# Seven gathers for twelve expert lists, and the gate product turned inside the next expert's first product

## The diff under test

Lists that fit side by side in 128 columns share a gather: the lists are put in seven groups, (1), (2), (3), (4, 5), (6, 7), (8, 9), (10, 11, 12), and the fifth list is now the one of the expert ranked 14, so that the sizes fit (each list has a fixed number of slots, from 128 down to 34). A gather of a group is still 32 matmuls of 128 columns. GpSimd makes the one-hot tiles of three groups before the steps begin and of each further group ahead of its use. The products, transposes, evictions and splits of a list work on its slots only, not on 128 rows. The four transposes of the gate product move from behind the next expert's first product into its middle. ScalarE and VectorE follow with another order: the copies of the turned product stand between the two halves of the split of `w2`, and VectorE splits the first half of the next `w1` a step earlier, before the gate product.

```diff
+    LIST_PLACES = (3, 4, 5, 6, 14, 7, 8, 9, 10, 11, 12, 13)
+    GROUPS = ((1,), (2,), (3,), (4, 5), (6, 7), (8, 9), (10, 11, 12))
+    def column_of(i):
+        return sum(slots_of(x) for x in GROUPS[group_of(i)] if x < i)
+    def next_group(i):
+        if listed(i) and i == GROUPS[group_of(i)][-1] and group_of(i) + 2 < len(GROUPS):
+            return group_of(i) + 2
+        return None
...
+    def slots_at(j):
+        return min(P, (2 * T // (j + 1) + 1) // 2 * 2)
...
-    def list_pool(pool, i):
-        if i > 2:
-            pool.wait_ge(X["gat"], since("gat", 4 * (i - 2)))
-        j = place(i)
-        for t in range(NT):
-            ins = pool.tensor_scalar(pickd[i % 2][:, t, :], slot1[:, :], slotk[:, t, j:j + 1], None, ALU.is_equal)
+    def list_pool(pool, g):
+        if g >= 2:
+            pool.wait_ge(X["gat"], since("gat", 4 * (g - 1)))
+        for i in GROUPS[g]:
+            j, c = place(i), column_of(i)
+            n = P - c if i == GROUPS[g][-1] else slots_of(i)
+            for t in range(NT):
+                ins = pool.tensor_scalar(pickd[g % 2][:, t, c:c + n], slot1[:, 0:n], slotk[:, t, j:j + 1], None,
+                                         ALU.is_equal)
         ins.then_inc(X["G"], 1)
...
     def rows_of(i, k, t):
         if listed(i):
-            return gact[i % 2][:, k, 0, :], gact[i % 2][:, k, 1, :]
+            tile, c, n = gact[group_of(i) % 2], column_of(i), slots_of(i)
+            return tile[:, k, 0, c:c + n], tile[:, k, 1, c:c + n]
...
-                ins = three_pass(pe, psum[:, bank + t, :], aH, aL, wh[:, k, :], wl[:, k, :], k == 0, k == KT - 1)
+                ins = three_pass(pe, psum[0:rows_in(i), bank + t, :], aH, aL, wh[:, k, :], wl[:, k, :], k == 0,
+                                 k == KT - 1)
             if k == KT // 2 - 1 and n >= H0:
                 ins.then_inc(X["fdone"], 1)
-            if k == 1 and after is not None:
+            if k == KT // 2 - 1 and after is not None:
                 after(pe)
...
         for i in range(1, E - 1):
             inner_tensor(pe, i, n_w3(i), 2)
-            gate_tensor1(pe, i + 1)
-            for t in range(tiles_of(i)):
-                turn_hidden(pe, i, t, i + 1)
-            if listed(i + 2):
-                gather_tensor(pe, i + 2, 0, 4)
+            gate_tensor1(pe, i + 1, lambda pe: turn_tiles(pe, i))
+            if next_group(i) is not None:
+                gather_tensor(pe, next_group(i), 0, 4)
             outer_tensor(pe, i)
...
     def moe_scalar(act):
...
             both_high(act, n_w1(i + 1))
-            both_high(act, n_w2(i))
+            high_half(act, n_w2(i), 0)
+            hidden_scalar(act, i)
+            high_half(act, n_w2(i), 1)
             silu_scalar(act, i + 1)
-            hidden_scalar(act, i)
-            if listed(i + 2):
-                gather_scalar(act, i + 2, 0)
-                gather_scalar(act, i + 2, 2)
+            if next_group(i) is not None:
+                gather_scalar(act, next_group(i), 0)
+                gather_scalar(act, next_group(i), 2)
             both_high(act, n_w3(i + 1))
...
     def moe_vector(dve):
...
+        low_half(dve, n_w1(2), 0)
         for i in range(1, E - 1):
             if i - 1 > NLIST:
                 dense_vector(dve, i - 1)
-            both_low(dve, n_w1(i + 1))
             product_vector(dve, i)
-            both_low(dve, n_w2(i))
+            low_half(dve, n_w1(i + 1), 1)
+            low_half(dve, n_w2(i), 0)
             hidden_vector(dve, i)
-            if listed(i + 2):
-                gather_vector(dve, i + 2, 1)
-                gather_vector(dve, i + 2, 3)
+            low_half(dve, n_w2(i), 1)
+            if next_group(i) is not None:
+                gather_vector(dve, next_group(i), 1)
+                gather_vector(dve, next_group(i), 3)
             both_low(dve, n_w3(i + 1))
+            if i < E - 2:
+                low_half(dve, n_w1(i + 2), 0)
```

More of the change, by code:

```diff
@@ L1898, in two_block_kernel @@
     posv = lr2.take("posv", [P, NT, E])
-    ROWS = 1 + sum(min(P, 2 * T // (j + 1)) for j in range(3, E - 1))
+    def slots_at(j):
+        return min(P, (2 * T // (j + 1) + 1) // 2 * 2)
+    ROWS = 1 + sum(slots_at(j) for j in range(3, E - 1))
     yrows = nc.dram_tensor("yrows", (ROWS, D), F32, kind="Internal").ap()
@@ L2386, in two_block_kernel, with group_of, columns_of @@
     H0 = n_w1(1)
+    LIST_PLACES = (3, 4, 5, 6, 14, 7, 8, 9, 10, 11, 12, 13)
+    GROUPS = ((1,), (2,), (3,), (4, 5), (6, 7), (8, 9), (10, 11, 12))
+    def group_of(i):
+        return next(g for g, steps in enumerate(GROUPS) if i in steps)
+    def column_of(i):
+        return sum(slots_of(x) for x in GROUPS[group_of(i)] if x < i)
+    def columns_of(g):
+        return sum(slots_of(x) for x in GROUPS[g])
+    def next_group(i):
+        if listed(i) and i == GROUPS[group_of(i)][-1] and group_of(i) + 2 < len(GROUPS):
+            return group_of(i) + 2
+        return None
     def listed(i):
@@ L2391, in place @@
     def place(i):
-        return i + 2 if listed(i) else E - 1 - i
+        return LIST_PLACES[i - 1] if listed(i) else E - 1 - i
     def slots_of(i):
-        return min(P, TOPK * T // (place(i) + 1))
+        return slots_at(place(i))
     def row_of(i):
@@ L2404, in tiles_of, with rows_in @@
         return 1 if listed(i) else NT
+    def rows_in(i):
+        return slots_of(i) if listed(i) else P
     def load_halves(sp, n, src):
@@ L2491, in lists_pool @@
         pool.wait_ge(X["slots"], since("slots", 1))
-        list_pool(pool, 1)
-        list_pool(pool, 2)
+        for g in range(3):
+            list_pool(pool, g)
         for i in range(1, NLIST + 1):
-            if i + 2 <= NLIST:
-                list_pool(pool, i + 2)
+            if i == 1:
+                list_pool(pool, 3)
+            elif next_group(i - 1) is not None and next_group(i - 1) + 2 < len(GROUPS):
+                list_pool(pool, next_group(i - 1) + 2)
             n = slots_of(i)
@@ L2500, in lists_pool @@
         pool.wait_ge(X["rows"], since("rows", 1))
-        pool.wait_ge(X["gat"], since("gat", 4 * NLIST))
+        pool.wait_ge(X["gat"], since("gat", 4 * len(GROUPS)))
         pool.wait_ge(X["zrow"], since("zrow", 16))
@@ L2519, in tokens_low, with gather_banks, gather_tensor @@
         dve.tensor_tensor(htL[:, t, :], htok[:, t, :], htH[:, t, :].bitcast(F32), ALU.subtract).then_inc(X["tL"], 1)
-    def gather_banks(i):
-        return (6, 7, 0, 1) if i == 1 else (1, 3, 6, 7)
-    def gather_tensor(pe, i, b0, b1):
+    def gather_banks(g):
+        return (6, 7, 0, 1) if g == 0 else (1, 3, 6, 7)
+    def gather_tensor(pe, g, b0, b1):
         if b0 == 0:
-            pe.wait_ge(X["G"], since("G", i))
+            pe.wait_ge(X["G"], since("G", g + 1))
             pe.wait_ge(X["tL"], since("tL", NT))
-            if i == 2:
+            if g == 1:
                 pe.wait_ge(X["acc"], since("acc", 1))
@@ L2536, in gather_tensor, with gathered, gather_out, gather_scalar @@
                     for t in range(NT):
-                        ins = pe.matmul(psum[:, gather_banks(i)[b], at:at + P], ht[:, t, P * k:P * (k + 1)],
-                                        pickd[i % 2][:, t, :], start=(t == 0), stop=(t == NT - 1))
+                        ins = pe.matmul(psum[:, gather_banks(g)[b], at:at + P], ht[:, t, P * k:P * (k + 1)],
+                                        pickd[g % 2][:, t, :], start=(t == 0), stop=(t == NT - 1))
             ins.then_inc(X["gat"], 1)
[L2541 to L2550, removed]
+    def gathered(g, b):
+        return gact[g % 2][:, 2 * b:2 * b + 2, :, :].rearrange("p k w n -> p (k w) n")[:, :, 0:columns_of(g)]
+    def gather_out(g, b):
+        return psum[:, gather_banks(g)[b], :].rearrange("p (q n) -> p q n", n=P)[:, :, 0:columns_of(g)]
+    def gather_scalar(act, g, b):
+        act.wait_ge(X["gat"], since("gat", 4 * g + b + 1))
+        act.activation(gathered(g, b), gather_out(g, b), ACT.Copy).then_inc(X["gaA"], 1)
+    def gather_vector(dve, g, b):
+        dve.wait_ge(X["gat"], since("gat", 4 * g + b + 1))
+        dve.tensor_copy(gathered(g, b), gather_out(g, b)).then_inc(X["gaV"], 1)
     def rows_of(i, k, t):
         if listed(i):
-            return gact[i % 2][:, k, 0, :], gact[i % 2][:, k, 1, :]
+            tile, c, n = gact[group_of(i) % 2], column_of(i), slots_of(i)
+            return tile[:, k, 0, c:c + n], tile[:, k, 1, c:c + n]
         ts = slice(P * t, P * (t + 1))
@@ L2569, in inner_tensor, with gate_tensor1 @@
                 aH, aL = rows_of(i, k, t)
-                ins = three_pass(pe, psum[:, bank + t, :], aH, aL, wh[:, k, :], wl[:, k, :], k == 0, k == KT - 1)
+                ins = three_pass(pe, psum[0:rows_in(i), bank + t, :], aH, aL, wh[:, k, :], wl[:, k, :], k == 0,
+                                 k == KT - 1)
             if k == KT // 2 - 1 and n >= H0:
                 ins.then_inc(X["fdone"], 1)
-            if k == 1 and after is not None:
```

(70 more changed lines are left out.)

## The program it belongs to

```python
def moe(h, router_w, router_bias, w1, w3, w2):
    ...
    gate = jnp.sum(jax.nn.one_hot(top_idx, N_EXPERTS, dtype=f) * wts[..., None], axis=1).astype(t.dtype)
    out = jnp.zeros_like(t)
    for e in range(N_EXPERTS):
        hid = jax.nn.silu(t @ w1[e]) * (t @ w3[e])
        out = out + gate[:, e:e + 1] * (hid @ w2[e])
    return out.reshape(shp)
```

## The kernel as it stood

| | |
|---|---|
| time, median of 3 runs | 1700.38 us (1699.16 to 1702.62) |
| time of the profiled execution | 1699.48 us, span 1697.7 us |
| busy share of the span | TensorE 91%, VectorE 61%, ScalarE 45%, GpSimd 14% |
| chain of waits, share of TensorE | 76% |
| gather matmuls (L2537) in that chain | 3% |
| HBM read | 283.16 MB, 172 GB/s over the span |

### Profiler output for the unedited kernel

The page is one execution under the profiler, slowest core; times in us unless marked ns, Lnnn a source line. Parts: engine busy times, 40 slices in busy tenths (PEclk is TensorE's granted clock), DMA queues, the critical chain, the costliest instruction groups (busy, mean ns, idle before and its releaser), DMA issues.

```text
span 1697.7 us, 23329 instructions
## 1 busy us (share of the span) xinstructions
PE 1545.6 (91%) x9498; PEld 1298.5 (76%) x9498; DVE 1032.5 (61%) x1306; ACT 771.9 (45%) x933; POOL 234.9 (14%) x303
## 2 busy tenths in 40 slices
PE   3999989796668889999999989999999999999997
PEld 2778876575558768888877777789999777899996
DVE  3657346747555677777785776565545645655445
ACT  4324323541332344666665334635334646444444
POOL 0013370232141121000001350010000000000000
PEclk8999999997679888999999999979999999999999
DMA  9867610010335534898887634324554444345441
GB/s 349 293 218 273 160 37 1 7 26 4 88 98 182 204 121 179 317 331 326 318 309 264 213 124 157 137 73 171 199 196 175 175 149 149 134 152 197 176 177 71
DMA packets 152530, 294.14 MB, mean 173 GB/s; under 512 B 33538, under 2 KB 36745, under 8 KB 152424
## 3 DMA queue, kind: packets, MB, share of 16 engines
q1 hardware_dynamic: 136024, 270.50, 44.9%
q0 software_dynamic: 6464, 18.61, 3.4%
q10 hardware_dynamic: 9936, 3.54, 0.8%
HBM read 283.16 MB, written 9.47 MB: 172 GB/s over the span
## 4 chain that ended last, share of the span: by engine, by line
PE 76%; DVE 8%; ACT 5%; issue 5%; DVEq 2%; DMA 1%; ACTq 1%; POOL 1%; POOLq 0%; SPq 0%
PE psum L215 20%; PE psum L216 20%; PE psum L217 20%; PE psum L2537 3%; DVE w_low L2432 1%; PE psum L3538 1%; PE psum L3562 1%; ACT w_high L180 1%; PE psum L795 1%; DMA raw<-in_w_out_dram 1%; DVE w_low L203 1%; PE psum L812 1%; PE psum L1584 1%; DVE blk L1220 1%; DVE outer L1217 1%
## 5 line engine op out<-in xcount | busy, mean ns | idle before, releaser
L185 DVE TENSOR_TENSOR w_low<-raw,w_high 128x4096 fp32r<-128x4096 f32 (+1 forms) x60 | 265.7, 4429 | 236.5 <-ACT w_high L180 236.1
L180 ACT ACTIVATE w_high<-raw 128x4096 fp32r<-128x4096 f32 (+1 forms) x62 | 223.6, 3610 | 130.0 <-DMA raw<-in_w_up_dram 86.0
L2432 DVE TENSOR_TENSOR w_low<-raw,w_high 128x2048 fp32r<-128x2048 f32 x90 | 202.8, 2296 | 43.8 <-ACT w_high L2424 43.6
L2424 ACT ACTIVATE w_high<-raw 128x2048 fp32r<-128x2048 f32 x90 | 165.7, 1909 | 8.8 <-DMA raw<-in_moe_w_dram 8.7
L217 PE MATMUL psum<-actA_high,w_low 128*128 128x256 f32 x512 | 144.9, 283 | 0.0
L216 PE MATMUL psum<-actA_low,w_high 128*128 128x256 f32 x512 | 144.9, 283 | 0.0
L215 PE MATMUL psum<-actA_high,w_high 128*128 128x256 f32 x512 | 144.8, 283 | 0.0
L215 PE MATMUL psum<-w_high,act_high 128*128 128x512 f32 x320 | 128.0, 400 | 14.7 <-DVE act_low L435 7.9
L216 PE MATMUL psum<-w_low,act_high 128*128 128x512 f32 x320 | 126.3, 395 | 0.0
L217 PE MATMUL psum<-w_high,act_low 128*128 128x512 f32 x320 | 126.0, 394 | 0.0
L215 PE MATMUL psum<-w_high,ff_high 128*128 128x512 f32 x256 | 100.0, 391 | 0.0
(11 more groups left out here) (570 smaller groups left out, 3485.1 us busy)
## 6 DMA issues: line engine op xcount, KB each, us to landing
raw<-in_moe_w_dram SPq DMA_DIRECT2D x90, 1024.0 KB, 6.3
raw<-in_w_in_dram SPq DMA_DIRECT2D x20, 2048.0 KB, 8.6
raw<-in_w_up_dram SPq DMA_DIRECT2D x16, 2048.0 KB, 8.0
raw<-in_w_down_dram SPq DMA_DIRECT2D x16, 2048.0 KB, 7.6
modw<-in_mod_w_dram SPq DMA_DIRECT2D x12, 2048.0 KB, 13.9
raw<-in_w_out_dram SPq DMA_DIRECT2D x6, 2048.0 KB, 8.7
raw<-in_w_gate_dram SPq DMA_DIRECT2D x4, 2048.0 KB, 7.7
raw<-in_moe_w_dram SPq DMA_DIRECT2D x3, 2048.0 KB, 8.2
```

The lines of the kernel that those rows point to most:

```text
L180: act.activation(WH[n % NSLOT][:, 0:elems], RAW[n % NSLOT][:, 0:elems], ACT.Copy).then_inc(s_wh, 1)
L185: dve.tensor_tensor(WL[n % NSLOT][:, 0:elems], RAW[n % NSLOT][:, 0:elems], WH[n % NSLOT][:, 0:elems].bitcast(F32), ALU.subtract).then_inc( ...
L2424: act.activation(WH[n % NSLOT][:, ps], RAW[n % NSLOT][:, ps], ACT.Copy).then_inc(s_wh if h else X["fwh"], 1)
L2432: dve.tensor_tensor(WL[n % NSLOT][:, ps], RAW[n % NSLOT][:, ps], WH[n % NSLOT][:, ps].bitcast(F32), ALU.subtract).then_inc(s_wl if h else ...
```

## A guess before measuring

The prediction took TensorE to bound the stage of the twelve lists. Five steps without a gather (15 us), the sixth (1 us) and three waits (8 us) sum to 24 us, giving 1676 us, 80% range 1667 to 1687.

## On the chip

The edit saved 1.1% of the run time.

The changed kernel took 1682.14 us (median of 4 runs, 1673.69 to 1691.51) against 1701.5 us (4 runs, 1699.16 to 1702.91): a ratio of 0.9894, 95% interval 0.9867 to 0.992. In the experiments it ran ten times more, beside more runs of the kernel before, and came to 0.9871 (0.9846 to 0.9897), 1682.78 against 1703.08 us. By these ratios it is faster by 18 us (1.1%) in the first comparison and by 22 us (1.3%) in the second.

A forecast was written before the change was run, and what follows sets the result against it.

The forecast's parts named there:

- Five gathers of 3.52 us lie on TensorE's path: Stage of the twelve lists: five of twelve gathers removed, each wholly on the path of TensorE, 5 x 3.52 = 17.6 us.
- A step without a gather takes 17.5 us: Expert steps left without a gather: 17.5 us each instead of 20.52, so five give 5 x 3.0 = 15 us.
- the 370 GB/s: Weight DMA in a step: rate extrapolated from 348 GB/s at share 0.94; one expert's 6.29 MB then need 17.0 us.
- The new order shortens VectorE's chain: Steps without a gather: split half ahead of the product, transposes in mid-product; 17.5 us a step against 18.6 us before.
- The waits between gate product and third product: Where no gather covered TensorE's wait: turning in mid-product removes three such waits, counted as 8 us together.
- the sixth step without a gather: The one step that already had no gather before, 18.6 us: it was to gain about 1 us.
- The 3.6 us behind the first dense expert: Wait between gate product and third product at 940.32 us, 3.6 us, to be removed by turning in mid-product.
- the wait of list twelve: Wait between gate product and third product after list twelve, about 2 us, to be removed by turning in mid-product.
- the wait behind the second dense expert: Wait between gate product and third product after the next dense expert, taken as about the same as 3.6 us.
- Narrower weight tiles change nothing: List matmuls on fewer columns of weights: no gain or cost, since the matmuls still stream 512 columns.
- The sum, 24 us: Whole gain: 15 us from five steps, 1 us from the sixth, 8 us from three waits.
- The way to the other side: Steps without a gather stay at 20.5 us, waiting for DMA or VectorE; reordered splits stall 0.4 us each step; about 1704 us.

## Afterwards

### Why the prediction was right

The main cause, stated outright: removing five of the twelve gathers took 17.2 of the 23.1 us that the list steps and dense steps lost. With twelve gathers and all else of the change in place, the stretch from the gather of step 1 to the last expert's silu took 287.5 us, with seven 270.3 us; the kernel before needs 293.4 us. A second kernel with twelve gathers, with the new order but all 128 rows for every list, took 286.4 us. The rest is the new order, which took TensorE's waits away (7.0 us), less about 1.1 us that the narrower weight tiles cost.

- *Five gathers of 3.52 us lie on TensorE's path, 17.6 us.* Right: 17.2 us. Before as after, TensorE had no idle time in a step with a gather, and in the changed kernel the step is 20.6 us with it and 17.1 to 17.3 us without.
- *A step without a gather takes 17.5 us, so five give 15 us.* Too careful by 2 us. Measured were 17.05 to 17.28 us. The reserve stood for VectorE and DMA. VectorE was busy 14.2 of 17 us and late for nothing, and the DMA went to 396 GB/s; the 370 GB/s that the prediction worked out from one window (348 GB/s at a share of 0.94) was no ceiling.
- *The new order shortens VectorE's chain, so that such a step comes near 17 us.* Right, and shown: with seven gathers but the transposes and splits in their old order the steps are 18.5 us. TensorE's wait for the low part of the turned gate product rose there from 8.6 us (4 times) to 13.9 us (9 times); it is gone in the changed kernel. Put as a sum, five gathers less are worth 17.2 us with the new order. With the old one, grouping and narrow tiles together gave 293.4 - 282.8 = 10.6 us; of the difference, 5.3 us is that added wait, and about 1.1 us the narrow tiles, if they cost there what they cost with the new order.
- *The waits between gate product and third product give 8 us, and the sixth step without a gather 1 us.* The mechanism is right, the size was too large: 9 us were forecast and about 7.4 us found. The new order alone, with twelve gathers and all 128 rows, took 7.0 us off the stretch, and the end of the stage gave 0.4 us. Two terms were mis-sized. The 3.6 us behind the first dense expert were read from that expert's first product to the third one, and about 1 us of them is its eight transposes, work that only moved: TensorE's longest wait there is 2.5 us. In the kernel before, all its waits in the stretch come to 109 - 103 = 6.0 us; the matmuls behind the wait of list twelve also came 0.43 us apart for 3.3 us, where they are 0.23 us apart in the steps before, which is about 1.5 us more; against that, a step with a gather is 20.56 us and not 20.52 with the new order alone. With it TensorE does not wait in the stretch at all (the kernel before, in the window that holds its waits, then the kernel with the new order alone):

```profile
868.00:977.00 109.00, 102.99 (x454) 84.19 (x454) 73.91 (x49) 51.27 (x36) 23.55 (x38) 0.98 0.71 250
```

```profile
687.00:973.00 286.00, 286.00 (x1428) 239.72 (x1428) 219.87 (x141) 180.06 (x135) 33.96 (x58) 1.00 0.84 302
```

The other mis-sized term is the wait behind the second dense expert, which was counted nearly like the first. TensorE's wait of 2.5 us there did end, but the time from the last expert's silu to its third product is VectorE's: 1007.39 - 976.96 = 30.4 us before, 990.28 - 960.26 = 30.0 us after. In the changed kernel TensorE waits later in it, 4.2 us for the last gate product. In the window of that stretch of the changed kernel TensorE is busy 24 of 30 us and VectorE 26:

```profile
960.00:990.00 30.00, 24.01 (x101) 19.31 (x100) 26.09 (x26) 9.26 (x8) 26.26 (x30) 0.94 0.33 109
```

- *Narrower weight tiles change nothing.* Nearly: with 34 columns a weight load took 110 ns instead of 190 ns, and TensorE's load time in a 17 us window fell to 8.6 us, but the matmuls that hide it still stream 512 columns. They came 0.227 us apart before and 0.233 us apart with 42 to 46 columns. With twelve gathers, all 128 rows in place of the slots made the stretch 1.1 us shorter, a cost that the prediction put at nothing. The Trainium skill, "TensorE: Matmul & The Clock Gate", section "LDWEIGHTS (loading the stationary operand)", says that a load goes by its columns; the traces agree in that, though by its formula 128 columns would need 107 ns (an estimate), and 188 to 192 ns were measured, so here the measurement decides.
- *The sum, 24 us, and 1676 us.* In the traces the stage, from its first one-hot tile to its last third product, became 380.1 - 358.0 = 22.1 us shorter. The measured time fell by 18 us in the first four runs and by 22 us in the next ten. The first profiles show what stands between the stage's gain and the time's: the part ahead of the stage ended 5.0 us later in the changed kernel's, what follows the stage took 690.3 us before and 690.5 us after, and 22.1 - 5.0 - 0.2 is the 16.9 us by which the profiled spans differ. The start of the stage moved between 627 and 634 us in five of six profiles, of the kernel before, the changed one and its variants, and was at 662 us in the sixth; in the two profiles of the changed kernel alone it differed by 3.6 us. That the 18 and the 22 us differ for this reason is likely, but not shown, since only one execution of each set was profiled. That the sum came near the stage's gain is in part luck, since its parts erred against each other: 2 us too little for the gathers, nearly 2 us too much for the waits, and nothing for the narrow tiles' 1.1 us or for the head of the stage, from the first one-hot tile to the end of the gather in step 1, which was 1.5 us longer in the first profile of the changed kernel.
- *The way to the other side,* weights as the new bound with steps that stay at 20.5 us, did not come: the DMA carried a step's 6.29 MB in 17.1 us.

### What to carry to other kernels

Work removed from the engine that bounds a stage is worth its full length only while the next chain is shorter than what is left; here five gathers of 3.5 us gave 17 us with transposes and splits reordered and under 12 us (10.6 us, and the 1.1 us that the narrow tiles cost) without. Look in the profile for the steps that already lack the work (one took 18.6 us where 17.0 us were TensorE's): they show what the rest will do. Count a removed wait only if the engine that waited also sets the end of that stretch, and count it without the work inside it that only moves.

### What the runs showed of the hardware

- One core moved 396 GB/s over 17 us, 6.53 of the 6.73 MB on the queue of the 1 MB weight loads (half panels), with TensorE, VectorE and ScalarE at work; the 370 GB/s extrapolated from a busy share of 0.94 was 7% too low.
- The length of a weight load followed its columns, 190 ns for 128 and 110 ns for 34, but the matmuls of 512 columns stayed about 0.23 us apart (0.227 us with 128, 0.233 us with 42 to 46).
- The same instructions took the same time within 0.2 us in 270 in two profiles, in a stretch at granted clock 1.00; where TensorE's clock is granted in part (0.79 to 1.00 in windows of 24 to 34 us at the head of the stage), the same kernel differed by 2.6 us in 58. What decides where the clock falls there was not tried.
